# Memory keys of one layer: their products moved from the memory stage to four joints of earlier layers, and kept in DRAM in between

### What does this kernel compute?

```python
for l in range(2):            # first kind
    x = layer_norm(ALPHA * x + 0.5 * swiglu(x, ...), ...)
    x = layer_norm(ALPHA * x + mixers(x @ w_in[l]) @ w_out[l], ...)
    x = layer_norm(ALPHA * x + 0.5 * swiglu(x, ...), ...)
for l in range(2):            # second kind
    x = x + 0.5 * rms(swiglu(rms(x), ...))
    x = x + rms(mixer_block(rms(x)))
    kv = rms(mem, mem_norm[l]) @ wkv[l]        # keys: columns 0..1023, values: 1024..2047
    x = x + rms(attention(rms(x) @ wq[l], kv) @ wo[l])
    x = x + 0.5 * rms(swiglu(rms(x), ...))
```

### Which lines change?

The keys of layer 0 of the second kind leave its memory stage. They are multiplied two pieces at a time in four joints: into layer 1 of the first kind (joint 1), before its in-projection (joint 2), before its second FFN (joint 3), and into layer 0 of the second kind (joint 4). The products of ones go from these four joints; the 24 + 24 products of two key pieces take their place, in eight quarters between the transposes. Each joint's 128 x 512 result is copied by ACT (`act_keys`) and stored to DRAM (`keys_out`), and SP loads all 1 MB in the memory stage. Layer 1 of the second kind keeps its stage.

The key pieces take numbers m-2 and m-1 in front of the next stage's first piece m. POOL writes w_lo of m-1, and both w_hi and w_lo of m and m+1 (`pool_keys`), where before ACT did w_hi and DVE w_lo; ACT follows with m+2. The memory is normed by POOL once, in layer 0 of the first kind (`pool_memory`). Line numbers below are those of the changed kernel where a row is marked so.

```diff
+        def pe_keys(pe, e, quarters):
+
+            for x in quarters:
+                c, part = divmod(x, 4)
+                if part == 0:
+
+                    pe.wait_ge(sem("pool_steps"), 5)
+                    pe.wait_ge(sem("split_low"), e + c + 1)
+                w = piece(e + c)
+                for k in (2 * part, 2 * part + 1):
+                    mm = three(ps[:, KEY_BANK, c * S:(c + 1) * S], at2(w, ALL, k, ALL),
+                               (mem_both[:, k, 0, :], mem_both[:, k, 1, :]), k == 0 and c == 0, k == KD - 1, skip_group_check=True)
+                if part == 3:
+                    mm.then_inc(sem("piece_used"), 1)
...
+        def pe_ln_turn_keys(pe, n, e):
+
+            q = turn0 + n - 1
+            pe_keys(pe, e, range(0, 4))
+            pe.wait_ge(sem("ln_act"), 3 * q + 1)
+            turn_four(n_tok, 0, 0, TURN_BANK)
+            for i in range(2):
+                pe.wait_ge(sem("ln_vec"), 2 * q + i + 1)
+                turn_tiles(n_tok, 1, range(2 * i, 2 * i + 2), TURN_BANK)
+            pe_keys(pe, e, range(4, 5))
+            pe.wait_ge(sem("ln_act"), 3 * q + 3)
+            for t in range(HALF):
+                turn_tiles(n_tok, t, range(4, 6), TURN_BANK)
+            pe_keys(pe, e, range(5, 7))
+
+            pe.wait_ge(sem("ln_turned"), 4 * q + 2)
+            for t in range(HALF):
+                turn_tiles(n_tok, t, range(6, 8), TURN_BANK - 2)
+            pe_keys(pe, e, range(7, 8))
+
...
+        def pe_x_turn_keys(pe, e):
+
+            pe_keys(pe, e, range(0, 6))
+            pe.wait_ge(sem("turn_in"), 1)
+            turn_four(x_tok, 0, 0, TURN_BANK)
+            pe.wait_ge(sem("turn_in"), 2)
+            turn_tiles(x_tok, 0, range(4, 6), TURN_BANK)
+            pe_keys(pe, e, range(6, 8))
+            pe.wait_ge(sem("turn_in"), 3)
+            turn_four(x_tok, 1, 0, TURN_BANK)
+            pe.wait_ge(sem("turn_in"), 4)
+            turn_tiles(x_tok, 1, range(4, 6), TURN_BANK)
+
+            pe.wait_ge(sem("in_ready"), C_FFN1 + 2)
+            for t in range(HALF):
+                turn_tiles(x_tok, t, range(6, 8), TURN_BANK - 2)
+
...
+        def act_keys(act, n, m):
+
+            act.wait_ge(sem("piece_used"), m)
+            if n:
+
+                act.wait_ge(sem("keys_kept"), 16 * n)
+            nc.scalar.activation(key_stage[:, :, :], two_tiles(KEY_BANK), ACT.Copy).then_inc(sem("keys_taken"), 1)
+            act.wait_ge(sem("split_high"), m + 2)
+            act_split(act, m + 2)
...
+        def pool_keys(pool, m):
+
+
+            pool.wait_ge(sem("split_low"), m - 1)
+            low_part(pool, m - 1)
+            for e in (m, m + 1):
+
+                pool.wait_ge(sem("split_high"), e)
+                pool.wait_ge(HERE[e % RAW], 16 * (e // RAW + 1))
+                pool.wait_ge(sem("piece_used"), e - SPLIT + 1)
+                nc.gpsimd.tensor_copy(w_hi[:, e % SPLIT, :], raw[:, e % RAW, :]).then_inc(sem("split_high"), 1)
+                low_part(pool, e)
+
+        def pool_memory(pool):
+
+            steps = Steps(pool, "pool_steps")
+            steps.n = 1
+            pool.wait_ge(positions_mem_here, 4 * 16)
+            rstd = keys_rstd.rearrange("p (q t) -> p t q", t=HALF)
+            for k in range(KD):
+                by_half = mem_raw[:, k, :].rearrange("p (t q) -> p t q", t=HALF)
+                ins = nc.gpsimd.tensor_tensor(by_half, by_half, rstd, ALU.mult)
+            steps.link(ins)
+            for k in range(KD):
+                ins = nc.gpsimd.tensor_scalar(mem_raw[:, k, :], mem_raw[:, k, :], keys_gain[:, k:k + 1], None, ALU.mult)
+            steps.link(ins)
+            steps.link(nc.gpsimd.tensor_copy(mem_both[:, :, 0, :], mem_raw))
+            nc.gpsimd.tensor_tensor(mem_both[:, :, 1, :], mem_raw, mem_both[:, :, 0, :].bitcast(F32), ALU.subtract)\
...
-                dve_ln(dve, steps, 2, rows_out(dve, 2, E1_END), E1_END + 1, turn=l < LAYERS - 1)
+                dve_ln(dve, steps, 2, rows_out(dve, 2, E1_END), None, turn=l < LAYERS - 1)
...
+
+                    dve.wait_ge(sem("split_low"), E1_FFN1 + 2)
                     low_part(dve, E1_FFN1 + 2)
...
-                pe_linear(pe, Q_KV, E_KV, [features] * 4, C_KV)
-                pe_wide(pe, Q_KV + 4, E_KV + 8, range(4))
-                pe_wide(pe, Q_KV + 6, E_KV + 12, (0, 1))
+                pe_linear(pe, Q_KV, E_KV, [features] * KEY_SLOTS, C_KV)
+                pe_wide(pe, Q_V, E_V, range(4), C_KV)
+                pe_wide(pe, Q_V + 2, E_V + 4, (0, 1))
...
+                if not KEY_SLOTS:
+
+                    sp.wait_ge(sem("merged"), 4)
+                    sp.wait_ge(sem("keys_kept"), 4 * 16)
+                    sp.dma_start(mem_k[:, :, :], kept_keys).then_inc(sem("keys_kept"), 16)
```

More of the change, by code:

```diff
@@ L316, in build @@
         y_gla = view(0, KD, S, of=work)
-        STAGES1 = np.cumsum([0, FFN_PIECES, 20, 8, FFN_PIECES]).tolist()
-        STAGES = np.cumsum([0, FFN_PIECES, 2 * MIX_SLOTS, 12, 8, 16, 8, 8, FFN_PIECES]).tolist()
-        E_LAST = LAYERS * (STAGES1[-1] + STAGES[-1])
+        STAGES1, STAGES, at = [], [], 0
+        for ahead in KEYS1:
+            starts = []
+            for keys, pieces in zip(ahead, (FFN_PIECES, 20, 8, FFN_PIECES)):
+                starts.append(at + keys)
+                at += keys + pieces
+            STAGES1.append(starts + [at])
+        at += KEYS_LAST
+        for l in range(LAYERS):
+            STAGES.append((at + np.cumsum([0, FFN_PIECES, 2 * MIX_SLOTS, 12, 8, 16 if l else 8, 8, 8, FFN_PIECES])).tolist())
+            at = STAGES[-1][-1]
+        E_LAST = at
         C1_PER_LAYER, C_PER_LAYER = 16, 34
@@ L520, in gate_up @@
                     pe.wait_ge(sem("split_low"), e + 1 + it * RAW)
+                    if key is not None and j == 1 and i == 1:
+                        pe.wait_ge(sem("keys_taken"), key + 1)
                     hi, lo = piece(e)
@@ L566, in pe_ffn, with pe_linear @@
             down(TILES - 1, last=True)
-        def pe_linear(pe, q0, e0, groups, chunk, together=1):
+        def pe_linear(pe, q0, e0, groups, chunk, together=1, key=None):
             e, begun = e0, []
@@ L576, in pe_linear @@
                     pe.wait_ge(sem("linear_taken"), q - 3)
+                if key is not None and q == 3:
+                    pe.wait_ge(sem("keys_taken"), key + 1)
                 for products in group(4 + q % 4, e):
@@ L765, in act_in_split, with act_ln_turn @@
                     .then_inc(sem("in_high"), 1)
-        def act_ln_turn(act, n, gain, bias):
+        def act_keys(act, n, m):
[5 more added lines that the diff above has]
+            act_split(act, m + 2)
+        def act_ln_turn(act, n, gain, bias, keys=False):
             for c in range(KD // 2):
@@ L1039, in dve_ln_turn, with dve_turn @@
                     .then_inc(sem("in_ready"), 1)
-        def dve_turn(dve, chunk, gain=None, bank=TURN_BANK, chunks=range(KD // 2)):
+        def dve_turn(dve, chunk, gain=None, bank=TURN_BANK, chunks=range(KD // 2), keys=False):
             for c in chunks:
@@ L1142, in dve_ln @@
                     .then_inc(sem("tok_stat"), 1)
-            low_half(dve, second, 0)
+            if second is not None:
+                low_half(dve, second, 0)
             scale(1)
@@ L1250, in act_post, with act_fold @@
                            "eps_rms4" if half else "eps_rms", scaled)
-        def act_fold(act, n, turn, chunk, gain, e):
+        def act_fold(act, n, turn, chunk, gain, e, key=None):
             def square(t):
@@ L1259, in act_fold @@
             square(0)
-            act_turn(act, turn, chunk, gain)
-            act_split(act, e)
+            act_turn(act, turn, chunk, gain, keys=key is not None)
+            if key is None:
+                act_split(act, e)
+            else:
+                act_keys(act, key, e - 2)
             square(1)
```

231 lines of the change are left out of this document (158 added, 73 removed).

### Where does the old version spend its time?

The page is one execution under the profiler, slowest core; times in us unless marked ns, Lnnn a source line. Parts: engine busy times, 40 slices in busy tenths (PEclk is TensorE's granted clock), DMA queues, the critical chain, the costliest instruction groups (busy, mean ns, idle before and its releaser), DMA issues.

```text
span 2670.7 us, 47125 instructions
## 1 busy us (share of the span) xinstructions
PE 2626.6 (98%) x18484; PEld 2309.1 (86%) x18484; DVE 1807.6 (68%) x2923; ACT 1392.8 (52%) x2194; POOL 217.9 (8%) x95
## 2 busy tenths in 40 slices
PE   9999999999999999999999999999999999999999
PEld 7888788888978888889999898888888999988887
DVE  6667766766767677767732856777775953475777
ACT  4456644544564454456623556446446643455544
...
DMA packets 613672, 444.52 MB, mean 166 GB/s; under 512 B 28224, under 2 KB 573536, under 8 KB 613024
## 3 DMA queue, kind: packets, MB, share of 16 engines
q1 hardware_dynamic: 613536, 442.62, 55.6%
...
HBM read 441.51 MB, written 1.05 MB: 166 GB/s over the span
## 4 chain that ended last, share of the span: by engine, by line
PE 88%; DVE 8%; ACT 2%; issue 1%; DMA 0%; POOL 0%; DVEq 0%; SPq 0%; ACTq 0%
PE ps L526 23%; PE ps L529 11%; PE ps L398 8%; PE ps L414 7%; PE ps L399 7%; PE ps L400 7%; PE ps L415 7%; PE ps L416 7%; DVE w_lo L980 1%; PE ps L731 1%; PE ps L1789 1%; PE ps L1779 1%; PE ps L707 1%; PE ps L1750 1%; PE ps L1781 1%
## 5 line engine op out<-in xcount | busy, mean ns | idle before, releaser
L980 DVE TENSOR_TENSOR w_lo<-raw,w_hi 128x1024 fp32r<-128x1024 f32 x700 | 855.4, 1223 | 397.1 <-ACT w_hi L758 395.7
L758 ACT ACTIVATE w_hi<-raw 128x1024 fp32r<-128x1024 f32 x796 | 839.7, 1055 | 454.3 <-PE ps L416 226.9
L526 PE MATMUL ps<-in_both,w_hi 128*128 128x512 f32 x2688 | 843.3, 395 | 1.3 <-DVE w_lo L980 1.3
L529 PEld LDWEIGHTS ps<-in_both,w_lo 128*128 128x128 f32 x2688 | 504.9, 188 | 117.7
L529 PE MATMUL ps<-in_both,w_lo 128*128 128x256 f32 x2688 | 528.1, 278 | 0.0
L398 PE MATMUL ps<-in_both,w_hi 128*128 128x256 f32 x1632 | 476.0, 292 | 20.1 <-DVE in_both L1051 7.4
L399 PE MATMUL ps<-in_both,w_hi 128*128 128x256 f32 x1632 | 462.8, 284 | 0.0
L400 PE MATMUL ps<-in_both,w_lo 128*128 128x256 f32 x1632 | 462.6, 283 | 0.0
L526 PEld LDWEIGHTS ps<-in_both,w_hi 128*128 128x128 f32 x2688 | 421.0, 189 | 14.8 <-DVE w_lo L980 2.6
L802 ACT ACTIVATE work<-ps 128x256 f32<-128x256 f32 x336 | 129.0, 384 | 524.6 <-PE ps L529 524.6
L980 POOL TENSOR_TENSOR w_lo<-raw,w_hi 128x1024 fp32r<-128x1024 f32 x90 | 217.4, 2421 | 2081.8 <-ACT w_hi L758 2081.7
...
## 6 DMA issues: line engine op xcount, KB each, us to landing
...
```

What stands on the lines that cost most here:

```text
L526: nc.tensor.matmul(bank.rearrange("p (a t) -> p a t", a=2), hi[:, k, :], in_both[:, k, :, :], start=(k == 0), stop=False, skip_group_check ...
L529: mm = nc.tensor.matmul(bank[:, 0:S], lo[:, k, :], in_hi[:, k, :], start=False, stop=(k == KD - 1), skip_group_check=True)
L758: nc.scalar.activation(w_hi[:, e % SPLIT, :], raw[:, e % RAW, :], ACT.Copy).then_inc(sem("split_high"), 1)
L980: eng.tensor_tensor(w_lo[:, e % SPLIT, :], raw[:, e % RAW, :], w_hi[:, e % SPLIT, :].bitcast(F32), ALU.subtract)\
```

### What were the times without the change?

| | |
|---|---|
| time, median of 3 runs | 2676.68 us (2670.9 to 2677.07) |
| profiled execution: time, span | 2672.51 us, 2670.7 us |
| TensorE busy, mean granted clock | 2626.6 us (98%), 0.997 |
| DVE, ACT, POOL busy | 1807.6, 1392.8, 217.9 us |
| DMA | 444.52 MB, 55.6% of 16 engines |

### Faster or slower?

The kernel needs nearly the same time, 0.15% more.

The changed kernel takes 2678.16 us (median of 20 runs, 2673.14 to 2683.40) against 2674.57 us (20 runs, 2670.60 to 2677.07) of the kernel before, run beside it: ratio 1.0015, 95% interval 1.0009 to 1.0021. That is 3.6 us slower, clear of the noise of the runs, and within the 0.3% that I called no change. Its profiled execution is one of the longest: 2683.31 us, span 2681.3.

What follows compares the result with a forecast made beforehand. TensorE's work was taken as 88% of the chain, with DVE's chain setting the joints' length. Terms -21.2 + 19.2 + 3.3 = +1.3 us on the profiled 2672.5 gave 2673.8; with 4.2 for the median, 2678, eight-in-ten range 2661 to 2690.

Steps and rivals of the forecast that it cites:

- 19.2 + 3.3: Added time: four joints (+4.8, +4.9, +3.5, +6.0) give 19.2 us, the norm of the memory 3.3 us.
- The memory stage, -21.2: Memory stage, second kind's layer 0: removing eight key pieces saves 21.2 us, leaving one 1.7 us wait before the sixth values.
- Rival 3: Memory stage: the keys' cover was worth more, or the 1 MB load stalls; 5 us, 2683; chance 0.08.
- POOL holds DVE: Joints: DVE's SBUF-to-SBUF operations stand until POOL's subtraction ends; the shift takes about 2 us instead of 0.16.
- rival 1: Joints and norm: POOL hardly holds DVE; joints +3.6 together, norm 1, sum -16.6 us, 2660; chance 0.17.
- that alone would be +2.1 us: Joint 1: TensorE's own products and transposes take 7.8 us against 5.7 before `begin`, +2.1 us.
- Joint 3, +3.5: Before the second FFN: DVE begins moments later, POOL's first subtraction is mostly over, so a smaller stall; +3.5 us.
- Joint 4, +6.0: Into second kind's layer 0: held shift and L1162 make x 5.1 us later, clock 1 us more; +6.0 us.
- rival 2: TensorE's clock falls in all joints (+7.5) or POOL's copy takes 2.4 us (+6): 2684 to 2686, both 2692; chance 0.22.
- POOL's copy, 1.4 us: Joints: POOL's rounding copy of 1024 columns takes 1.4 us, between bounds 0.95 and 2.4.
- the page's 1.2 us: Joints: estimate from the Trainium skill that POOL's copy takes half a subtraction, 1.2 us, making the sum 1.5 us less.
- The norm, +3.3: Layer 0's out-projection, first kind: POOL's memory norm ends about 291, its long subtraction holding DVE; +3.3 us, bounds 0 and 6.

Runs made afterwards that it cites:

- e1: The changed kernel timed and profiled once more, nothing altered: 2675.32 us, ratio 1.0006 to the kernel before.
- e4: Changed kernel with seven eighths of each of POOL's subtractions in the joints left out (w_lo stale): 2667.72 us, ratio 0.9969 to the kernel before.
- e10: Changed kernel; in joints POOL keeps w_lo of m-1 and roundings, DVE writes w_lo of m and m+1; norm later, in short pieces: 2658.67 us, 0.9948.
- e2: Changed kernel with POOL's memory norm started later, in layer 0's second FFN, its copy and long subtraction cut in 8: 2670.77 us, 0.9987.
- e8: Changed kernel with products of ones in TensorE's joint waits (3 in joints 1 to 3, 9 and 4 in joint 4): 2673.73 us, 0.9992.

### Why was the prediction right, and where it was not?

**The sum.** 2678 was forecast and 2678.16 measured, and so close a hit is luck. The forecast was +1.3 us on 2676.7, the median of only 3 runs of the kernel before; its 20 runs have a median of 2674.57, so the change was +3.6 us. A base 2.1 us too high and a change 2.3 us too small cancel. The second batch of the changed kernel gave 2675.32 beside 2675.04, +0.3 us; +1.3 lies between the two. Against e1, whose joints 1 to 3 are at full clock, the terms for added work were 19.2 + 3.3 = 22.5 and measured 4.17 + 3.62 + 4.04 + 2.31 + 7.88 = 22.0; the sum +1.3 and measured +0.7. But here too the errors of the single terms cancel: -1.2, -0.9 and -1.2 in joints 1 to 3, +1.9 in joint 4, +0.9 at the norm.

**The memory stage, -21.2.** Right in size, place and mechanism: -21.23, one wait for w_lo before the sixth values. The 1 MB load cost nothing that I see. Rival 3 is out.

**POOL holds DVE.** Right (rows of joint 1, e4), and rival 1 is out: the second shift took 2.01 us, and 1.9 us of joint 1's 3.6 go when the subtractions do. Only the length behind it was argued wrongly. (That DVE works without a pause to 517 in the kernel before isn't so either: it waits 0.59 us for ACT ahead of the first chunk.) I let DVE's splits of the chunks set the end of `begin`, and had it through at 13.6. In fact TensorE has no wait from 509.24 on; e4 and e10 show it busy for 13.7 us of the joint. What lengthens joints 1 to 3 is the time of one stall, the shift's, plus TensorE's own work. I named this second part ("that alone would be +2.1 us") and then let it disappear behind DVE's; it is 1.7 in joint 1 (e4). The forecast windows of 16.4, 16.3 and 16.4 us against 15.67, 15.68 and 15.95 (e1) were near for that reason. Of the window's 4.1 us in joint 1 another 0.5 are given back: TensorE no longer waits 0.56 us for DVE's seed in the FFN, since it comes later.

**Joint 3, +3.5.** Measured +2.31 (the first profile, e1 and e2). The step "the stall is smaller" was right and the size not: the second shift takes 1.04 us (e1), and taking the subtractions away saves only 0.35 us there.

**Joint 4, +6.0.** The window was forecast at 22.5 and measured 23.33 and 23.72. The places were right: the shift at 2.03, L1299 (L1162 before) at 3.24 for two, TensorE's wait of 4.35 for x. The second wait, 2.19 us for in_both, I had taken as gone. The clock cost more than the 1 us I took: it was 0.78 in e1, and e8, at full clock with ones in the waits, has the same joint in 20.79 us, so I estimate 2.9 us for it and 4.3 for the rest, where I had 5. That is rival 2 in one joint of four. In joints 1 and 2 the fall comes and goes from run to run and costs 1.5 and 1.4 us (the first profile against e1), not the 2.5 of rival 2; that it would cost 5 us at most was too low a bound besides, for by the prediction's own 5.5 + 2.3 us the half clock could take up to 7.8.

**POOL's copy, 1.4 us.** It is 1.04, near the lower bound. *The Trainium skill (GPSIMD Engine Reference, Engine selection) has one-input work at about line rate and two-input work about twice slower than on VectorE; here the rounding of 1024 columns takes 1.04 us and the subtraction 2.4 against VectorE's 1.23, which agrees, but the norm's scaling, with one input, does not.* (By the slope in the prediction, 0.4 us a joint for 0.4 us of copy, the page's 1.2 us would have taken 0.8 us off the four joints, not 1.5.) These are POOL's groups:

```profile
L1123 POOL TENSOR_SCALAR arena<-arena 128x256 f32<-128x256 f32 x8 | 7.4, 934 | 0.1
L1120 POOL TENSOR_TENSOR arena<-arena 128x256 f32<-128x256 f32 x8 | 5.8, 768 | 273.4 <-DMA arena<-kept_rstd 273.4
```

One input and a scalar for each partition takes 934 ns for 256 columns, the product of two inputs 768. I had 0.4 and 0.7.

**The norm, +3.3.** This is the mis-sized term: 4.17 in e1, 8.44 in the first profile, and with e2 in its place 0.5. I counted the hold of the long subtraction on DVE, but put POOL's end at about 291, where it is 294.67, mainly because the eight scalings take 7.35 us and not 3.2. Nor did I count that the rounding copy ahead of the subtraction holds DVE too (the split of in_both in the first profile, 3.00 us in place of 1.29; in e1 the split is just ahead of it, and the first w_lo is held instead), nor the clock behind a wait of that length. Its upper bound of 6 didn't hold the 8.44.
